# Key products of the sample batches without the wait for rotary, their sums moved, and a gate tile kept whole, in a hybrid-attention decoder step

**Trace summary.** How to read it: one execution, slowest core, us unless ns; L and a number is a source line. 1 busy time by engine, 2 the same in 40 slices (tenths; PEclk the granted TensorE clock), 3 DMA queues, 4 the chain that set the end, 5 groups by cost and what they waited for, 6 DMA issues and landing times.

```text
span 1270.5 us, 14712 instructions
## 1 busy us (share of the span) xinstructions
PE 1208.2 (95%) x6107; PEld 512.1 (40%) x6122; DVE 414.3 (33%) x919; ACT 233.9 (18%) x459; POOL 74.2 (6%) x79
## 2 busy tenths in 40 slices
PE   9999999999999999999999999989999989899996
PEld 4456667675533333333333333323333323333332
DVE  3275653335532323223142222313131322222233
ACT  2212433230211121111111011111011110101012
POOL 0443004200200000000000000000000000000000
PEclk9999999999999999999999999999999999999998
DMA  9999998989799999999999999999999999999994
GB/s 341 394 334 379 376 364 290 327 284 420 261 397 400 428 428 427 428 429 427 427 428 427 429 428 427 428 426 428 429 428 428 428 427 427 428 429 428 429 425 161
DMA packets 75176, 503.42 MB, mean 396 GB/s; under 512 B 6352, under 2 KB 31568, under 8 KB 49488
## 3 DMA queue, kind: packets, MB, share of 16 engines
q1 hardware_dynamic: 73248, 498.15, 96.7%
q0 software_dynamic: 848, 2.36, 0.6%
q10 hardware_dynamic: 1008, 1.90, 0.4%
HBM read 499.47 MB, written 37.03 MB: 422 GB/s over the span
## 4 chain that ended last, share of the span: by engine, by line
PE 64%; DMA 31%; DVE 2%; issue 1%; ACT 1%; SPq 0%; DVEq 0%; ACTq 0%
DMA ring<-in_w_gate_up 20%; PE ps L1808 19%; PE ps L1847 11%; PE ps L1277 7%; PE ps L1193 6%; DMA arena<-in_w_gate_up 4%; DMA tail<-in_w_gate_up 3%; DMA late<-in_w_gate_up 3%; PE ps L1708 3%; PE ps L1764 3%; PE ps L1558 2%; PE ps L1571 2%; PE ps L1825 1%; PE ps L1255 1%; PE ps L1727 1%
## 5 line engine op out<-in xcount | busy, mean ns | idle before, releaser
L1808 PE MATMUL ps<-ring,cq 128*64 128x512 f32 x1232 | 280.4, 596 | 21.5 <-DMA ring<-in_w_gate_up 21.5
L1808 PEld LDWEIGHTS ps<-ring,cq 128*64 128x64 f32 x1232 | 83.8, 136 | 192.5 <-issue 142.4
L1847 PE MATMUL ps<-ring,cq 128*64 128x512 f32 x592 | 134.3, 595 | 0.7 <-issue 0.7
L1277 PE MATMUL ps<-arena,ring 128*128 128x288 f32 x384 | 102.6, 412 | 2.6 <-ACT ring L936 2.6
L2341 DVE TENSOR_REDUCE tail<-ps 128x1 f32<-128x288 f32 x15 | 6.9, 458 | 293.3 <-PE ps L1740 293.3
L1077 ACT ACTIVATE cq<-ps 128x512 f32<-128x512 f32 x32 | 19.1, 597 | 452.0 <-PE ps L1825 452.0
L1277 PEld LDWEIGHTS ps<-arena,ring 128*128 128x128 f32 x384 | 69.6, 189 | 26.5 <-issue 5.9
L1847 PEld LDWEIGHTS ps<-ring,cq 128*64 128x64 f32 x592 | 41.0, 136 | 73.4 <-issue 69.8
L2369 DVE TENSOR_TENSOR x_tok<-x_tok,ps 64x512 f32<-64x512 f32 (+2 forms) x51 | 43.9, 860 | 65.5 <-PE ps L1764 60.0
L1193 PE MATMUL ps<-ring,arena 128*128 128x512 f32 (+1 forms) x192 | 64.1, 597 | 0.1
L1091 ACT ACTIVATE cq<-ps 64x512 f32<-64x512 f32 x32 | 18.9, 590 | 230.5 <-PE ps L1847 230.5
(11 more groups left out here) (390 smaller groups left out, 1313.2 us busy)
## 6 DMA issues: line engine op xcount, KB each, us to landing
ring<-in_w_gate_up SPq DMA_DIRECT2D x77, 2048.0 KB, 42.5
ring<-in_w_down SPq DMA_DIRECT2D x37, 2048.0 KB, 43.9
tail<-in_w_gate_up SPq DMA_DIRECT2D x13, 2048.0 KB, 42.2
late<-in_w_gate_up SPq DMA_DIRECT2D x12, 2048.0 KB, 42.2
cq<-in_w_gate_up SPq DMA_DIRECT2D x12, 2048.0 KB, 42.5
arena<-in_w_gate_up SPq DMA_DIRECT2D x12, 2048.0 KB, 43.2
ring<-in_w_in SPq DMA_DIRECT2D x9, 2048.0 KB, 12.2
out_dil_k_s<-in_cache_dil_k SPq DMA_DIRECT2D x8, 2044.0 KB
```

The source lines that it names most:

```text
L1277: ins = pe.matmul(bank(gate_bank(m))[:, 0:TT], wblk[AREA[6 + m // 4]][:, k, (m % 4) * P:(m % 4 + 1) * P], hT_v[:, k, :], start=(k == 0), s ...
L1808: ins = pe.matmul(bank(gu0 + u)[64 * h:64 * h + 64, :], xTe[:, k % 4, (k // 4) * 64:(k // 4) * 64 + 64], pair_buf[slot][:, a:a + 512], sta ...
L1847: ins = pe.matmul(bank(7 if last else 5)[64 * h:64 * h + 64, :], aT[:, kk % 4, (kk // 4) * 64:(kk // 4) * 64 + 64], pair_buf[slot][:, a:a ...
```

**Starting point.**

- median of 3 runs (lowest to highest): 1272.92 us (1272.34 to 1274.77)
- profiled execution: its own time, span: 1272.34 us, 1270.5 us
- busy: PE, DVE, ACT, POOL: 95%, 33%, 18%, 6% of the span
- chain that ended last: PE 64%, DMA 31%, DVE 2%
- DVE rotary and the hT scaling between: 86.26 to 96.11 us
- POOL, keys of batch 5: 80.50 to 85.45 us
- PE waits on DMA between 80 and 400 us: none listed
- DMA traffic over the span: 503.42 MB, mean 396 GB/s

**Reference program.**

```python
h = rmsnorm(x, norm_attn)
qa, ka, va, qb, kb, vb, qc, gate_logits = split(h @ w_in)          # rotary on qa, ka, qb, kb
oa = sliding_window(qa, ka, va, 128, sinks)
ob = dilated(qb, kb, vb, pairs=((128, 1), (512, 4), (2048, 16)))   # sample: against a cache of 2048 keys
oc = memory_attention(qc, mk, mv)
g = sigmoid(gate_logits)                                          # 3 gates of 1024 channels
merged = g0 * (oa @ w_br_a) + g1 * (ob @ w_br_b) + g2 * (oc @ w_br_c)
x = x + merged @ w_out
y = rmsnorm(x + moe_top4_of_32(rmsnorm(x, norm_ffn)), norm_final)
```

**Patch.** GpSimd no longer waits for the end of rotary before the keys of batch 6. VectorE sums batch 5 right after rotary and before the transpose evictions; batches 6 and 7 move to behind units 0 and 1, and nothing stands behind unit 2. TensorE computes the fourth gate tile of the sample part in one piece, after the first two groups of probability transposes, where half of it stood before them.

```diff
--- before.py
+++ after.py
@@ -807,8 +807,6 @@
             for b in range(NB_S):
 
                 pool.wait_ge(*keys_in(b))
-                if b == 6:
-                    pool.wait_ge(S["rope_done"], 6)
                 if b == 7:
                     pool.wait_ge(S["q_rep_in"], 16 * 2 * NQ_S)
                 k = k_dil[b].rearrange("p (c n) -> p c n", n=256)
@@ -1474,15 +1472,13 @@
             gate_tile()
             gate_tile()
             gate_tile()
-            gate = gate_open()
-            gate_products(gate, range(KC // 2))
 
             pe.wait_ge(S["s_p_ready"], 1)
             srcs = [PR_B[:, c * P:(c + 1) * P] for c in range(7)] + [PR_A[:, v, 0:P] for v in range(2)] + \
                    [PR_C[:, c * P:(c + 1) * P] for c in range(2)]
             for g in range(3):
                 if g == 2:
-                    gate_products(gate, range(KC // 2, KC))
+                    gate_tile()
                     pe.wait_ge(S["s_pt_evicted"], 1)
                 for j, src in enumerate(srcs[4 * g:4 * g + 4]):
                     ins = pe.transpose(bank(4 + g % 2)[:, j * P:(j + 1) * P], src, ident)
@@ -2019,6 +2015,7 @@
                 r, nq = NTOK[t], 20 if t < 2 else 12
                 rope(t, q_tok[0:r, t, 0:nq * HD], nq, "rope_done")
                 rope(t, kv[0:r, t, 0:384], 6, "rope_done")
+            sum_keys(5)
             for n in range(TR_Q):
                 evict_tr(TR_H + n, TR_H + n)
 
@@ -2061,14 +2058,14 @@
                 link(v.reciprocal(st(u, 2), st(u, 1)))
                 v.tensor_tensor(pr, pr, st(u, 2).unsqueeze(2).to_broadcast([P, 4, nk]), ALU.mult).then_inc(S["p_ready"], 1)
 
-            SUMS_BEHIND = (0, 1, 2)
+            SUMS_BEHIND = (0, 1)
             unit_stats(0)
             for u in range(NU):
                 if u + 1 < NU:
                     unit_stats(u + 1)
                 unit_norm(u)
                 if u in SUMS_BEHIND:
-                    sum_keys(5 + SUMS_BEHIND.index(u))
+                    sum_keys(6 + SUMS_BEHIND.index(u))
 
 
             for b in range(NB_S):
```

**After the run.** Change in run time: +0.57%.

The changed kernel took 1280.35 us (median of 4 runs, 1278.94 to 1281.73) against 1272.63 us for the kernel before on the same chip: ratio 1.0057, interval 1.004 to 1.0076. Measured once more in another series, with 6 runs, it was 1280.32 us against 1272.09 us, ratio 1.0066 (1.0047 to 1.0085). It is slower, by 7.7 to 8.2 us. The profiled execution had a span of 1279.0 us, 8.5 us more than before.

The account below looks back on a forecast made before the run. TensorE was taken to set the pace, the weight stream following its progress. A first eviction 5.0 us later plus 0.8 us in the sample part gave +5.8 us on 1272.9 us: 1278.7 us, range 1273.0 to 1282.0 us.

Parts of the forecast that it names:

- The sum of +5.8 us: Whole kernel: 5.0 us from the later first eviction plus 0.8 us from the sample part, added to 1272.9 us.
- TensorE sets the pace here, and a delay reaches the end whole: From last projection to router TensorE's chain has almost no gap; a delay before 340 us reaches the end whole.
- GpSimd's multiplications and VectorE's rotary take turns: Rotary work: keys of batches 6 and 7, 9.8 us, collide on SBUF operands; about 6.5 us become VectorE waits.
- The reduction of batch 5, moved ahead of the evictions, uses up what is left of their slack of 3.74 us: Before the first eviction: 2.28 us reduction plus 6.5 us waits, less 3.74 us slack, stall TensorE 5.0 us.
- The whole gate tile costs 0.8 us: Sample part: TensorE waits for probabilities until 233.26 us instead of starting half a tile at 232.43 us; values 0.8 us later.
- Nothing comes back from the softmax loop: Softmax loop: removing the third reduction gives about 0.1 us at most; TensorE waited for no dot keys freed earlier.

**Why the prediction was right, and where its terms were off.**

The prediction was 1278.7 us, range 1273.0 to 1282.0, slower at 0.64; measured were 1280.35 us, against 1272.63 us before. The direction held, and so did the mechanism: the main cause is the collision of GpSimd's key multiplications with VectorE's rotary work, and with GpSimd's wait alone put back the changed kernel took 1273.87 us against 1271.98 us before, so of a loss of 7.7 to 8.2 us only 1.9 us were left. The sum of +5.8 us was about 2 us short. The profiles show one term that it left out, the low clock of TensorE behind its wait (4), and one that was set too low (5).

1. *TensorE sets the pace here, and a delay reaches the end whole.* The profiles bear it out. The delay of TensorE at the start of the branch products was 10.2 us in the profiled execution (1.2 us of it from before the change acts), 9.3 us in a repetition, and the spans differed by 8.5 and 7.7 us. The missing 1.7 us belong to the profile before: there TensorE waited 2.79 us for expert weights, and 16 products behind that wait took 5.35 us for 3.60 us, at a granted clock of 0.66 over 850 to 855 us. The medians rose by 7.7 to 8.2 us; how often the unprofiled executions hold such a stretch is not on record.

2. *GpSimd's multiplications and VectorE's rotary take turns.* Right, and this is the main cause. Without its wait for the end of rotary GpSimd multiplied the keys of batches 6 and 7 from 85.90 to 96.19 us, on top of rotary; rotary with the hT scaling inside it took 16.84 us instead of 9.85 us, its operations lasting 0.8 to 1.8 us for 0.32 us. With that wait alone put back into the changed kernel the time fell to 1273.87 us against 1271.98 us before (ratio 1.0017), rotary to 9.85 us, and TensorE's wait for VectorE's first eviction (the copy of transposes out of PSUM) vanished. The estimate of 6.5 us of waits for VectorE was close to the 7.0 us measured (7.7 us in a repetition), but partly by luck: the rest of GpSimd's 9.8 us was to fall on the hT scaling, and that did not run beside the multiplications, it came behind them. The Trainium skill (SBUF — State Buffer, "Who interferes with whom") says that a VectorE instruction with two SBUF inputs contends with a GpSimd instruction that reads SBUF, not with one that only writes it, and that reductions never contend on trn2. The trace agrees on each: rotary operations stretched under the multiplications, one of 128x48 elements 1.16 us long there and 0.20 us under the fill at 96.23 us, and 2.27 us for a reduction while GpSimd multiplied batch 5.

3. *The reduction of batch 5, moved ahead of the evictions, uses up what is left of their slack of 3.74 us.* Right as a term that exists only together with the collision. In the changed kernel with GpSimd's wait put back, the reduction cost nothing: from the first transposes to the prompt softmax it was 18.87 us as before, and 1.34 us of slack were left. With the collision alone, in the kernel before without that wait, the time rose to 1276.47 us (ratio 1.0034) and TensorE waited 3.4 us. With both it waited 5.0 us, in a repetition 5.6 us; 5.0 us had been forecast.

4. *The missing term: what TensorE does after the wait.* The sum priced the wait and took TensorE to go on at its old pace. Behind it the granted clock was 0.53 from 107.3 to 113.1 us, where it had been 1.00, and groups of gate products took 2.12 us for 1.14 us: 7.83 us were lost in the stage that held a wait of 5.01 us, so 2.8 us more. In a repetition it was 2.2 us (7.83 - 5.59). With eight extra products, whose results nobody reads, put in the wait the clock stayed at 1.00 and the stage was 2.04 us shorter. That this saving reaches the end is not shown: the times were 1279.82 us against 1280.32 us in the same rounds, and with ten extra products 1280.85 us. In each of these two profiles a later wait, with the low clock behind it, cost as much again as had been gained (2.2 us with eight products, 1.75 us with ten). The Trainium skill (TensorE: Matmul & The Clock Gate, "Part 1: The HAM clock gate") names two rates for the array, 1.2 and 2.4 GHz, by how busy it has been; the trace agrees, with products at nearly twice their time and then back at 1.14 us.

5. *The whole gate tile costs 0.8 us.* The mechanism was right, the size low. TensorE waited 1.84 us for the probabilities, and the products with the values began 1.26 us later against the sample softmax; 0.4 us of that is VectorE's own chain, which took 13.6 us for 13.2 us. 0.8 us is the difference of two fixed times; the sample softmax itself varied between 13.2 and 14.2 us in the profiles, as GpSimd's work on the expert biases hit other instructions of VectorE, and without the half tile TensorE pays for each of these. In one profile TensorE's clock fell behind this wait too, and the stage was 3.3 us longer than before. As the only change, the whole gate tile made no difference that can be measured (1273.36 us against 1271.98 us, ratio 1.0004, 0.9992 to 1.0017), though its profile shows the stage 1.86 us longer.

6. *Nothing comes back from the softmax loop.* Right. From the prompt softmax to the sample softmax it was 101.94 us for 102.03 us before: the reduction taken from behind unit 2 lay beside work of TensorE, and the dot keys that it releases earlier had not been waited for.

**What to carry to other kernels.**

Before a wait between VectorE and GpSimd is dropped because no data needs it, look whether it keeps two-operand SBUF work of both apart, and add what the slower engine delays; slack that two moved pieces would each fit into is spent once. Price a new wait of TensorE twice, with and without the products behind it at the low clock: behind the wait for the first eviction here that was 2 to 3 us on top of 5.0 to 5.6 us. A filler tile in front of a wait buys more than its mean: it hides the spread of what is waited for.

**What the runs showed of the hardware that was not expected.**

- A single wait of TensorE of 3.4 us was followed by a granted clock of 0.76 over 103 to 110 us, one of 5.0 us by 0.53 over 107.3 to 113.1 us. A wait of 2.33 us was followed by 0.83 over 240 to 250 us, while one of 2.43 us at the same place of another kernel was followed by transposes at their full-clock 1.09 us.
- The same holds for waits for expert weights at about 850 us: behind one of 2.79 us and one of 2.07 us 16 products took 5.35 us, behind one of 2.43 us in another kernel 3.65 us. Such a stretch costs 1.75 us and can stand in a profile of the kernel before as well.
- GpSimd lost little in the collision: 10.3 us for two batches beside rotary (85.90 to 96.19 us), 9.8 us alone; VectorE lost 7.0 us.
- A float32 product of 128x384 is two matmul instructions in the trace and took 0.64 us in a row of ten, where 0.45 us had been scaled from the mean duration of one instruction of 128x512 (597 ns).
